# Gated-linear heads: the product of ones takes the squared output as two rounded parts, one head later

### Which function is being tuned?

```python
def head_rms(x):
    return x * lax.rsqrt(jnp.mean(x * x, axis=-1, keepdims=True) + EPS)

def mixer(h, s0_ret, s0_hg, use_rope, lp):
    proj = h @ lp['w_in']
    ...
    q = jax.nn.silu(hq.reshape(B, L, HG_HEADS, HG_DK).astype(f32)) * (HG_DK ** -0.5)
    iv = hi.reshape(B, L, HG_HEADS, HG_DV).astype(f32)
    f_f = lb[0] + (1.0 - lb[0]) * jax.nn.sigmoid(hff.reshape(B, L, HG_HEADS, HG_DK).astype(f32))
    f_b = lb[1] + (1.0 - lb[1]) * jax.nn.sigmoid(hfb.reshape(B, L, HG_HEADS, HG_DK).astype(f32))
    of2, sf2 = gla_scan(q, 1.0 - f_f, iv, jnp.log(f_f), s0_hg[:, 0])
    ob2, sb2 = gla_scan(flip(q), flip(1.0 - f_b), flip(iv), flip(jnp.log(f_b)), s0_hg[:, 1])
    o_hg = head_rms(of2 + flip(ob2)) * lp['hg_norm_w'].astype(f32).reshape(HG_HEADS, HG_DV)
    o_hg = o_hg.reshape(B, L, HG_VW) * jax.nn.silu(hog.astype(f32))
    y_hg = o_hg.astype(h.dtype) @ lp['w_hg_proj']
    ...
```

### Which lines change?

The squared output `o_sq` is copied by ScalarE into an fp32r tile (`o_sq_hi`), right behind the square; GpSimd subtracts to get the rest (`o_sq_lo`). The product of ones then is four fp32r matmuls of 320 columns, accumulating the two parts. It moves from behind the last projection of the head into the first projection that follows, between k-tiles 2 and 3. ScalarE's split of the next head's slab 2 moves ahead of its wait for that product.

```diff
+        o_sq_hi, o_sq_lo, hg_ones = sb("hg_sqhi", [P, T], F32R, scope), sb("hg_sqlo", [P, T], F32R, scope), sb("hg_ones", [P, P], F32R, scope)
...
         def hg_act(act, m, h, next_evac, slabs):
 
-            split_hi_act(act, *slabs[0])
             act.wait_ge(hg_out, m + 1)
...
                 act.wait_ge(hg_o, m + 1)
                 act.activation(o_sq[:], mix_r[0][:, 0:T], ACT.Square).then_inc(hg_osq, 1)
+                act.wait_ge(hg_osq, m + 1)
+                act.activation(o_sq_hi[:], o_sq[:], ACT.Copy).then_inc(hg_sqhi, 1)
 
             if h is not None:
                 hg_start_act(act, h, squares, lambda: next_evac(4))
...
                 squares()
                 next_evac(4)
+            if h is not None:
+                split_hi_act(act, "hg", 2, h + 1)
             act.wait_ge(hg_ss, m + 1)
...
+        def hg_square_pool(pool, m):
+
+            pool.wait_ge(hg_sqhi, m + 1)
+            pool.tensor_tensor(o_sq_lo[:], o_sq[:], o_sq_hi[:].bitcast(F32), ALU.subtract).then_inc(hg_sqlo, 1)
...
         def hg_ss_pe(pe, m):
-            pe.wait_ge(hg_osq, m + 1)
-            for b in range(2):
-                last = pe.matmul(mix[1][:, b, 0:HT], ones[:], o_sq[:, b * HT:(b + 1) * HT], start=True, stop=True)
+            pe.wait_ge(hg_sqlo, m + 1)
+            for n, part in enumerate((o_sq_hi, o_sq_lo)):
+                for b in range(2):
+                    last = pe.matmul(mix[1][:, b, 0:HT], hg_ones[:], part[:, b * HT:(b + 1) * HT], start=(n == 0), stop=(n == 1))
             last.then_inc(hg_ss, 1)
 
-        def hg_body_pe(pe, m, name, i):
+        def hg_body_pe(pe, m, name, i, behind=None):
...
-            next_head(0)
+            next_head(0, range(0, 3))
+            if behind is not None:
+                hg_ss_pe(pe, behind)
+            next_head(0, range(3, 8))
             hg_vt_pe(pe, m)
...
             next_head(4, range(6, 8))
-            hg_ss_pe(pe, m)
...
                 if name == "hg":
                     split_hg(pool)
+                    with pool.Fori(0, HG_HEADS) as m:
+                        hg_square_pool(pool, m)
...
-            with pe.Fori(1, HG_HEADS) as h:
-                hg_body_pe(pe, h - 1, "hg", h)
-
-            hg_body_pe(pe, HG_HEADS - 1, "ret", 0)
-            project(pe, "ret", 5, 0, h_hi, h_lo)
+            hg_body_pe(pe, 0, "hg", 1)
+            with pe.Fori(2, HG_HEADS) as h:
+                hg_body_pe(pe, h - 1, "hg", h, h - 2)
+
+            hg_body_pe(pe, HG_HEADS - 1, "ret", 0, HG_HEADS - 2)
+            project(pe, "ret", 5, 0, h_hi, h_lo, ks=range(0, 3))
+            hg_ss_pe(pe, HG_HEADS - 1)
+            project(pe, "ret", 5, 0, h_hi, h_lo, ks=range(3, 8))
...
+            act.activation(hg_ones[:], ones[:], ACT.Copy)
             hg_start_act(act, 0)
             act.wait_ge(hi_done, ST.index("hg", 2, 1))
+            split_hi_act(act, "hg", 2, 1)
```

More of the change, by code:

```diff
@@ L1547, in build @@
         hg_vt, hg_sin_ld, hg_dec, hg_fin = (sem("hg_" + n) for n in ("vt", "sin", "dec", "fin"))
-        hg_keyed = sem("hg_keyed")
+        hg_keyed, hg_sqhi, hg_sqlo = sem("hg_keyed"), sem("hg_sqhi"), sem("hg_sqlo")
         N_ARG = LEVELS + 2
```

### Where does the old version spend its time?

One profiled execution on the slowest core, in us unless ns is written; L12 is line 12 of the kernel. 1 busy time (PEld: TensorE's weight loads), 2 busy tenths in 40 slices (PEclk: granted clock), 3 DMA queues, 4 the chain that ended last, 5 costly groups with the idle time before them and its releaser, 6 DMA issues.

```text
span 1873.4 us, 32184 instructions
## 1 busy us (share of the span) xinstructions
PE 1838.6 (98%) x12548; PEld 1804.7 (96%) x12548; DVE 1348.0 (72%) x2118; ACT 716.7 (38%) x1094; POOL 398.6 (21%) x210
## 2 busy tenths in 40 slices
PE   5999999999999999999999999999999999999997
PEld 1999999999999999999999999999999999999997
DVE  5778899885698888888855555654648778826855
ACT  3224432442276666666542224000124144403432
POOL 0450010005200000000044433555552600050010
PEclk9999999999999999999999999999999999999999
DMA  7333225121221111112152221333322422221312
GB/s 309 121 126 133 78 98 208 70 101 57 80 69 62 39 62 60 50 62 73 37 156 90 96 81 63 124 124 135 124 68 68 157 102 81 89 80 67 124 46 68
DMA packets 50455, 179.73 MB, mean 96 GB/s; under 512 B 6960, under 2 KB 11696, under 8 KB 45872
## 3 DMA queue, kind: packets, MB, share of 16 engines
q1 hardware_dynamic: 43776, 168.88, 25.7%
q10 hardware_dynamic: 6576, 9.43, 1.6%
HBM read 170.94 MB, written 4.72 MB: 94 GB/s over the span
## 4 chain that ended last, share of the span: by engine, by line
PE 91%; DVE 3%; ACT 3%; issue 1%; DMA 1%; ACTq 0%; SPq 0%; DVEq 0%
PE acc L410 56%; PE acc L1184 12%; PE mix L1184 9%; PE mix L1836 4%; PE acc L443 3%; PE mix L513 1%; ACT x_norm L1388 1%; PE mix L1868 1%; PE mix L2164 1%; PE mix L1855 1%; PE mix L2148 1%; DMA ada_head<-ada_scale_dram 1%; PE mix L1863 0%; PE mix L2159 0%; PE mix L660 0%
## 5 line engine op out<-in xcount | busy, mean ns | idle before, releaser
L384 POOL TENSOR_SCALAR w_hi<-raw 128x1024 fp32r<-128x1024 f32 x103 | 129.7, 1259 | 1397.2 <-PE acc L410 786.3
L410 PE MATMUL acc<-h_hi,w_hi 128*128 128x320 f32 x1664 | 393.4, 318 | 6.5 <-DVE h_lo L718 4.4
L410 PE MATMUL acc<-h_hi,w_lo 128*128 128x320 f32 x1664 | 381.9, 311 | 0.0
L410 PE MATMUL acc<-h_lo,w_hi 128*128 128x320 f32 x1664 | 381.6, 310 | 0.0
L410 PEld LDWEIGHTS acc<-h_hi,w_hi 128*128 128x128 f32 x1664 | 277.3, 190 | 10.0 <-issue 5.2
L410 PEld LDWEIGHTS acc<-h_hi,w_lo 128*128 128x128 f32 x1664 | 281.2, 189 | 0.0
L410 PEld LDWEIGHTS acc<-h_lo,w_hi 128*128 128x128 f32 x1664 | 281.1, 190 | 0.0
L386 POOL TENSOR_TENSOR w_lo<-raw,w_hi 128x1024 fp32r<-128x1024 f32 x103 | 270.0, 2622 | 8.6
L410 PE MATMUL acc<-u_hi,w_hi 128*128 128x320 f32 x704 | 163.8, 310 | 1.9 <-DVE w_lo L400 1.0
L410 PE MATMUL acc<-u_hi,w_lo 128*128 128x320 f32 x704 | 163.5, 310 | 0.0
L410 PE MATMUL acc<-u_lo,w_hi 128*128 128x320 f32 x704 | 163.5, 310 | 0.0
(11 more groups left out here) (320 smaller groups left out, 3618.0 us busy)
## 6 DMA issues: line engine op xcount, KB each, us to landing
raw<-w_dram SPq DMA_DIRECT2D x176, 512.0 KB, 3.8
pair_raw<-wp_dram SPq DMA_DIRECT2D x32, 1024.0 KB, 4.8
ada_raw<-ada_dram SPq DMA_DIRECT2D x56, 512.0 KB, 4.4
ada_head<-ada_scale_dram SPq DMA_DIRECT2D x8, 512.0 KB, 15.2
ada_head<-ada_shift_dram SPq DMA_DIRECT2D x8, 512.0 KB, 15.2
x<-x_dram SPq DMA_DIRECT2D x2, 1280.0 KB, 9.1
ret_swap<-pre ACTq DMA_DIRECT2D x32, 80.0 KB, 3.9
y_dram<-x SPq DMA_DIRECT2D x16, 160.0 KB, 1.9
```

The costliest lines, as they stand in the source:

```text
L384: pool.tensor_scalar(w_hi[:, slot, :], raw[:, slot, :], 1.0, 1.0, ALU.mult, ALU.mult).then_inc(hi_done, 1)
L410: last = pe.matmul(acc[g][:, b, 0:HT], w[:, s, k * P:(k + 1) * P], tile[:, b * HT:(b + 1) * HT], start=(k == 0 and n == 0), stop=(k == k_t ...
```

### How long did it take before?

| | before |
|---|---|
| time, median of 3 runs | 1875.17 us (1874.22 to 1877.31) |
| the profiled execution | 1875.22 us, span 1873.4 us |
| TensorE (PE) busy | 1838.6 us, 98% of the span |
| TensorE in the stretch 635 to 688 us (one head) | 53.00 of 53.00 us |
| VectorE (DVE) in that stretch | 45.36 us |
| ScalarE (ACT) in that stretch | 34.49 us |
| GpSimd (POOL) in that stretch | 0.00 us |
| PE share of the chain that ended last | 91% |
| product of ones, per head | 4 matmuls of 320 columns (two passes of two halves), 432 ns each in the records |

### What was expected?

TensorE was taken to bound the stretch, with its own time and waits. Seven head ends at about 1.3 us (9.1 us) less about 0.5 us at the eighth gave +8.6 us: 1883.8 us, range 1879 to 1887.

### Faster or slower?

Change in run time: +0.61%.

| | before | after |
|---|---|---|
| median time | 1875.18 us (1874.22 to 1877.31) | 1886.79 us (1885.07 to 1887.94) |
| ratio, 95% interval | | 1.0061 [1.0051, 1.0070] |
| the profiled execution | 1875.22 us, span 1873.4 us | 1887.94 us, span 1886.1 us |

The change makes the kernel 11.6 us slower, where 8.6 us were forecast. TensorE's work is the same to within 1.3 us (1837.3 us busy, 1838.6 us before); the time has gone into waits. This is TensorE at the same head's end in the changed kernel (timeline; start, duration, engine, line, operation, [idle before]); it answers to the earlier trace rows.

What follows compares the result with a forecast made beforehand.

Steps and rivals of the forecast that it cites:

- The product stood in a hole: Head end on TensorE: next projection waits for ScalarE's copy out anyway; moving the product adds 0.6 us inside that projection.
- The rounding copy lengthens the hole: ScalarE between square and logarithm: the rounding copy costs 0.65 to 0.75 us and delays the copy out by as much.
- The cheaper product: Product of ones on TensorE: fp32r form takes 0.6 us instead of 1.06 us, saving about 0.46 us a head taken alone.
- those seven ends: Seven head ends: each costs about 0.7 + 0.6 = 1.3 us, 9.1 us in all.
- the later norm: VectorE's norm after the moved product: should fit in the three k-tiles and VectorE's sums; no cost given.
- the eighth head: Last head's end: followed by a projection into the other accumulator set, so it gains about 0.5 us.
- The subtraction on GpSimd "should fit": GpSimd's subtraction for the low part: should fit in the three k-tiles and VectorE's sums; no cost given.
- The strongest case to the other side: Head ends: ScalarE reaches the copy out earlier, eight savings of 0.46 us show, 1871.5 us; chance of faster 0.04.

### Why was the prediction right, and where it fell short?

The forecast was 1883.8 us, slower, within 1879 to 1887; 1886.79 us were measured. The main cause is the one it named. The product of ones was moved out of a stretch in which TensorE had to wait anyway, into one in which it is busy (this alone, for seven heads, cost 6.9 us), and a rounding copy made the wait longer (this alone cost 5.1 us); the cheaper product gives 3.3 us of it back. The total came out 3.0 us above the forecast, near the upper end of its range, mainly because the last head cost time where a gain was forecast.

- **The product stood in a hole, a stretch in which TensorE waits anyway.** Forecast: the next projection needs the accumulator set of the last one, so it starts when ScalarE's copy-out ends, with or without the product. Shown: with the plain fp32 product of seven heads moved into the next projection, and only ScalarE's split of one slab moved along, the kernel took 1882.43 us, 6.9 us more, near the length of seven products (1.06 us each).
- **The rounding copy lengthens the hole.** Forecast 0.65 to 0.75 us an end; with the copy alone added to the kernel before, its result unused, the kernel took 1880.64 us, 5.1 us more, 0.73 us an end. In the changed kernel's trace TensorE loses 1.83 us at an end instead of 1.06 us.
- **The cheaper product.** Forecast 0.6 us instead of 1.06 us; the trace shows 0.59 us. The 6.9 and 5.1 us less this saving make 8.7 us for seven heads. With the last head's product alone put back as it was, the kernel was 9.0 us slower than before, and 9.1 us were forecast for those seven ends.
- **What failed: the later norm was taken to fit at the last head.** The forecast gave the eighth head, whose end has no such wait, a gain of 0.5 us, and said that the later norm should fit. The trace shows that gain at TensorE, but also the norm of the last head ending 1.6 us later against TensorE: the rounding copy holds ScalarE up there too (0.74 us), and the logarithm waits 0.24 us for the later product. ScalarE waits for the norm before it loads retention's tables and copies out two of retention's projections; the first of these copies had been just in time, and now TensorE waits 1.3 us for it, and 2.0 us instead of 1.2 us for the second. Net of the gain this is the mis-sized term: 2.2 us instead of -0.5 us, since with only the last head's product back in its old form and place, without its copy and subtraction, the kernel took 1884.55 us. The waits are shown; the 2.2 us are not sharp, for the intervals of the two times overlap and a fall of the clock can be part of them.
- **The subtraction on GpSimd "should fit": right in the time, not in the reason.** It does slow VectorE, whose product beside it takes 1.86 us instead of 0.82 us. In the changed kernel the longer hole hides that: with the subtraction on VectorE the time was 1886.62 us, the same, and TensorE never waited for VectorE's norm between the heads. Once the rounding copy was moved behind the copy-out, the hole shrank but the time stayed at 1886.7 us, for TensorE then waited for VectorE; with the subtraction left out as well it was 1879.19 us.

The strongest case to the other side, a product that saves 0.46 us a head, was real but conditional: with three k-tiles of another projection in the hole the change's product gave 1872.36 us, 0.9980 [0.9971, 0.9989] of the kernel before, and the plain product in the same order 1875.36 us, which is the time of the kernel before. Whether the cheaper product would gain in its old place was not run.

What stays open is the granted clock. In the profiles of the changed kernel and of the one with the copy behind the copy-out it fell behind the 2.00 us wait at the start of retention, and in the changed kernel this cost 1.5 us; with the subtraction on VectorE it did not fall at the same place. How much of the spread of 2.9 us between executions, and of the 11.6 us, comes from that was not measured.

### What carries over to other kernels?

Before work is taken off a busy engine, look at what the next instruction behind it waits for: here the old product cost nothing because a copy-out of the same accumulator ended when it did, and moving it cost nearly its whole length (0.98 us of 1.06 us). Here the cheaper form was seen to pay only once something else filled the place it left, k-tiles for the other accumulator. And an operation put on an engine that is busy only 38% of the span, as ScalarE is here, is not free if it stands in the list that the critical engine waits for: the rounding copy cost 0.73 us a head.

### What did the runs show of the hardware that was not expected?

- VectorE and GpSimd did not run side by side on tensors in SBUF: the product of the gate took 1.86 us instead of 0.82 us, the five scans 3.02 us instead of 1.68 us (one of them 1.74 us instead of 0.39 us), while GpSimd subtracted for 1.5 to 1.7 us. VectorE's operation that reads PSUM (the gated output, 0.88 us) had the same length in both kernels, but it had started 0.64 us ahead of the subtraction and shared only its last 0.24 us with it, so it tells little of PSUM.
- TensorE's granted clock went from 2.4 to 1.2 GHz behind single waits of about 2 us in otherwise full stretches: behind 2.00 us at 981 us in the changed kernel and behind 2.02 us at 528 us in the kernel whose first head end was filled with k-tiles of another projection (0.50 between 530 and 532 us). The seven waits of 1.66 to 1.76 us at the head ends of the changed kernel were followed by no fall. With the subtraction on VectorE, a wait of 2.81 us at that place of retention was followed by none either, but one of 1.76 us at a head's end, at 900 us, by 0.50 between 902 and 904 us (windows of that kernel). So such a wait can cost more than its own length, but need not.

```profile
902.00:904.00 2.00, 2.00 (x10) 2.00 (x9) 1.92 (x7) 0.47 (x1) 0.00 (x0) 0.50 0.00 0
...
982.00:984.00 2.00, 2.00 (x16) 2.00 (x15) 2.00 (x5) 0.17 (x1) 0.00 (x0) 1.00 0.82 227
```
